# The first slab of the dense down product begun a stage early, and two slabs of the mixing stage run side by side

**Profiler page.** How to read it: one execution, slowest core, us unless ns; L and a number is a source line. 1 busy time by engine, 2 the same in 40 slices (tenths; PEclk the granted TensorE clock), 3 DMA queues, 4 the chain that set the end, 5 groups by cost and what they waited for, 6 DMA issues and landing times. The chain is left out here.

```text
span 4145.6 us, 42433 instructions
## 1 busy us (share of the span) xinstructions
PE 3763.9 (91%) x14816; PEld 2508.7 (61%) x14816; DVE 2716.0 (66%) x4486; ACT 1555.1 (38%) x2475; POOL 1023.4 (25%) x764
## 2 busy tenths in 40 slices
PE   8998989887777787788999999998999999999998
PEld 6886566332323333334678877867884857667885
DVE  3894667876766766777554467358644536566987
ACT  2454433222322322322244323446432324334775
POOL 0792032333333333333123443410000000000000
PEclk9998999999999999999999999999999999999999
DMA  4561068999999999999723365308859578796995
GB/s 182 172 182 56 26 220 310 399 420 415 416 416 415 416 414 419 414 416 416 290 90 91 97 225 192 93 29 353 320 184 401 218 290 349 267 387 229 380 379 205
DMA packets 189583, 1160.04 MB, mean 280 GB/s; under 512 B 20944, under 2 KB 20944, under 8 KB 76496
## 3 DMA queue, kind: packets, MB, share of 16 engines
q1 hardware_dynamic: 89232, 521.18, 33.9%
q0 software_dynamic: 76896, 548.44, 32.2%
q10 hardware_dynamic: 23264, 88.02, 5.9%
HBM read 1143.40 MB, written 14.16 MB: 279 GB/s over the span
## 5 line engine op out<-in xcount | busy, mean ns | idle before, releaser
L1895 PE MATMUL psum<-row,diag 128*128 128x512 f32 x1432 | 689.2, 626 | 201.1 <-ACT diag L1732 200.7
L1578 DVE CUSTOM_DVE_ANT_0 row<-row,psum 128x1024 f32<-128x1024 f32 x410 | 499.4, 1218 | 268.7 <-DMA row<-in_peer_uv,expert 268.0
L1895 PEld LDWEIGHTS psum<-row,diag 128*128 128x128 f32 x1432 | 270.5, 197 | 593.2 <-ACT diag L1732 304.2
L1557 POOL DMA_INDIRECT row<-in_peer_uv,expert x410 | 389.4, 950 | 714.4 <-DMA row<-in_peer_uv,expert 409.8
L3147 PE MATMUL psum<-exp_high,exp_xt 128*128 128x512 f32 x1056 | 420.5, 398 | 6.0 <-DVE exp_begun L3508 2.5
L1732 ACT ACTIVATE diag<-consts_sb,coef 128x128 f32<-128x128 f32 x446 | 157.9, 395 | 592.0 <-DVE coef L1586 589.7
L3147 PE MATMUL psum<-exp_high,exp_xlow 128*128 128x512 f32 x880 | 344.1, 391 | 0.0
L3104 POOL COPY exp_number<-moe_slot_token 128x1 uint32<-128x1 uint32 x14 | 4.6, 329 | 1059.1 <-PE psum L3123 1007.3
L3147 PEld LDWEIGHTS psum<-exp_high,exp_xt 128*128 128x128 f32 x1056 | 198.8, 188 | 50.2 <-issue 2.8
L1788 ACT ACTIVATE acts<-acts 128x2 f32<-128x2 f32 x255 | 51.3, 201 | 366.9 <-DVE acts L1578 366.9
L3178 PE MATMUL psum<-exp_high,exp_ht 128*128 128x512 f32 x480 | 187.7, 391 | 0.8 <-DVE exp_htlow L3463 0.8
(11 more groups left out here) (795 smaller groups left out, 8646.4 us busy)
## 6 DMA issues: line engine op xcount, KB each, us to landing
exp_wring_more<-in_moe SPq DMA_DIRECT2D x77, 1024.0 KB, 6.1
slab_ring<-in_w_in SPq DMA_DIRECT2D x116, 512.0 KB, 3.9
slab_ring<-in_moe SPq DMA_DIRECT2D x52, 1024.0 KB, 6.4
exp_wring<-in_moe SPq DMA_DIRECT2D x52, 1024.0 KB, 7.7
h<-in_moe SPq DMA_DIRECT2D x52, 1024.0 KB, 6.5
x<-in_moe SPq DMA_DIRECT2D x52, 1024.0 KB, 5.8
squares<-in_moe SPq DMA_DIRECT2D x52, 1024.0 KB, 6.0
exp_wring_last<-in_moe SPq DMA_DIRECT2D x26, 1024.0 KB, 6.8
```

The lines of the kernel that those rows point to most:

```text
L1557: pool.indirect_dma_start(out=s.pair[row % PAIRS], out_offset=None, in_=d["peer_uv"], in_offset=bass.IndirectOffsetOnAxis(ap=s.expert[:, g ...
L1578: dve.tensor_tensor_reduce(at, at, tokens[g // PH], 1.0, 0.0, ALU.mult, ALU.add, s.act[:, g % 2, j:j + 1]).then_inc(row_used.sem, 1)
L1895: mm = pe.matmul(sums[:, half * T:(half + 1) * T], s.diag[:, number[g, j] % DIAGS, :], v_part(g, j)[:, half * T:(half + 1) * T], start=fir ...
```

**Starting point.**

| what | value |
|---|---|
| time, median of 3 | 4145.96 us |
| the profiled execution: its own time, its span | 4147.42 us, 4145.6 us |
| TensorE busy over the span | 91% |
| VectorE, ScalarE, GpSimd busy | 66%, 38%, 25% |
| 573 to 612 us (mixing): TensorE busy, VectorE busy | 36.54, 31.98 of 39 us |
| 612 to 645 us (mixing): TensorE busy, VectorE busy | 33.00, 21.60 of 33 us |
| 2420 to 2426 us (dense down begins): TensorE busy, granted clock | 3.01 of 6 us, 0.66 |
| 2440 to 2560 us (dense down): TensorE busy, VectorE busy | 117.55, 103.55 of 120 us |

**Task.**

```
# first block, end of token_mixer
merged = sigmoid(ga) * y_att + sigmoid(gc) * y_conv      # y_att = attention output @ w_attn_o
xs = xs + g1 * (merged @ w_out)                          # both weights 1024 x 1024

# second block, dense layer, d_ff = 2816
def _dense_swiglu(u, w_gate, w_up, w_down):
    h = silu(u @ w_gate) * (u @ w_up)
    return h @ w_down
```

**Patch.** In `mix_out`, slabs 8 and 9 are worked side by side: TensorE waits until both are split, does chunks 0 to 6 of slab 8, then of slab 9, and then chunk 7 of each. The first four row fetches are issued after the rounding of the source instead of before.

In `dense_up`, ScalarE rounds the first down slab into `down_first` (laid over `crow`), and TensorE does its eleven high-by-high products at the end of the stage. `dense_down` goes on with the same bank: high by low, then, with the low part now made by VectorE, low by high. The condition is loaded into `crow` after that slab is used, and its Silu moves behind the rounding of slab 2.

```diff
 # mix_out, TensorE
-                for i in range(KT):
+                pair = [(base + KT + i) % SLOTS for i in range(2)]
+                pe.wait_ge(self.taken, base + KT - SLOTS + 2)
+                pe.wait_ge(slab_split.sem, slab_split.at(KT + 2))
+                for chunks in (range(KT - 1), range(KT - 1, KT)):
+                    for slot in pair:
+                        for k in chunks:
+                            pe.wait_ge(split.sem, split.at(KT + k + 1))
+                            at = slice(k * P, (k + 1) * P)
+                            for n, (w, x) in enumerate(((s.high, s.mhigh), (s.low, s.mhigh), (s.high, s.mlow))):
+                                mm = pe.matmul(self.bank[:, slot, :], w[:, slot % 2, at], x[:, k, :], start=k == 0 and n == 0, stop=k == KT - 1 and n == 2)
+                        if KT - 1 in chunks:
+                            mm.then_inc(self.slab_used, 1)
+                for i in range(2, KT):
                     pos = base + KT + i
                     pe.wait_ge(self.taken, pos - SLOTS + 1)
-                    self.fine(pe, s, KT, source=(s.mhigh, s.mlow), ready=None if i else KT)(pos % SLOTS, i).then_inc(self.slab_used, 1)
+                    self.fine(pe, s, KT, source=(s.mhigh, s.mlow), ready=None)(pos % SLOTS, i).then_inc(self.slab_used, 1)
 # mix_out, ScalarE
+                self.round_source(act, s, s.o)
                 for n in range(ROW_SLOTS):
                     self.fetch_row(act, s, self.d["ada"], columns, n)
-                self.round_source(act, s, s.o)
 # dense_up, TensorE
                 self.slabs(pe, SLOTS, N - SLOTS, self.fine(pe, s, SLOTS, ready=None))
+                pe.wait_ge(self.taken, base + N - SLOTS + 1)
+                pe.wait_ge(done.sem, done.at(HALF_FT))
+                pe.wait_ge(downed.sem, downed.at(1))
+                for k in range(HALF_FT):
+                    pe.matmul(self.bank[:, 0, :], s.down_first[:, k * P:(k + 1) * P], s.hidden[0][:, k, :], start=k == 0, stop=False)
 # dense_up, ScalarE
+                def round_down():
+                    pos = base + N
+                    act.wait_ge(self.landed[pos % SLOTS], 16 * (pos // SLOTS + 1))
+                    act.wait_ge(self.slab_used, base + SLOTS)
+                    act.activation(s.down_first[:], self.ring[pos % SLOTS][:, 0:HALF_FT * P], ACT.Copy).then_inc(downed.sem, 1)
...
+                    if i == N - 1:
+                        round_down()
                     act.wait_ge(self.slab_used, base + i + 1)
 # dense_down, SyncE
+                sp.wait_ge(self.slab_used, base + 1)
                 sp.dma_start(self.crow[:, 1, :], self.d["cond"][:, 2, :]).then_inc(second.sem, 16)
 # dense_down, TensorE
-                    pe.wait_ge(self.taken, base + i - SLOTS + 1)
                     if i == 0:
-                        pe.wait_ge(rounded.sem, rounded.at(1))
                         for k in range(HALF_FT):
-                            at = slice(k * P, (k + 1) * P)
-                            for n, x in enumerate((s.hidden[0][:, k, :], s.hidden[1][k])):
-                                pe.matmul(self.bank[:, 0, :], s.high[:, 0, at], x, start=k == 0 and n == 0, stop=False)
-                        pe.wait_ge(split.sem, split.at(1))
+                            pe.matmul(self.bank[:, 0, :], s.down_first[:, k * P:(k + 1) * P], s.hidden[1][k], start=False, stop=False)
+                        pe.wait_ge(first_low.sem, first_low.at(1))
                         for k in range(HALF_FT):
                             mm = pe.matmul(self.bank[:, 0, :], s.low[:, 0, k * P:(k + 1) * P], s.hidden[0][:, k, :], start=False, stop=False)
                         mm.then_inc(self.slab_used, 1)
                         continue
-                    pe.wait_ge(split.sem, split.at(i + 1))
+                    pe.wait_ge(self.taken, base + i - SLOTS + 1)
+                    pe.wait_ge(split.sem, split.at(i))
 # dense_down, ScalarE
-                for i in range(2):
-                    round_slab(i)
+                round_slab(1)
                 for n in range(ROW_SLOTS):
                     self.fetch_row(act, s, self.d["ada"], columns, n)
-                act.wait_ge(second.sem, second.at(16))
-                act.activation(self.crow[:, 1, :], self.crow[:, 1, :], ACT.Silu).then_inc(ready.sem, 1)
                 for i in range(2, N):
                     round_slab(i)
+                    if i == 2:
+                        act.wait_ge(second.sem, second.at(16))
+                        act.activation(self.crow[:, 1, :], self.crow[:, 1, :], ACT.Silu).then_inc(ready.sem, 1)
 # dense_down, VectorE, ahead of its row products
+                dve.tensor_tensor(s.low[:, 0, :], self.ring[base % SLOTS][:, 0:WIDTH], s.down_first[:].bitcast(F32), ALU.subtract).then_inc(first_low.sem, 1)
```

More of the change, by code:

```diff
@@ L2540, in dense_up @@
         made, halved, done = self.sig("hidden_made"), self.sig("hidden_rounded"), self.sig("hidden_split")
+        downed = self.sig("second_cond")
         N = 2 * FT
@@ L2591, in dense_up @@
             signal.close(FT)
+        downed.close(1)
         self.close_split(N)
@@ L2602, in dense_down @@
         second, ready = self.sig("second_cond"), self.sig("cond_ready")
+        first_low = self.sig("hidden_split")
         x_summed, averaged = self.sig("x_summed"), self.sig("averaged")
@@ L2636, in _ @@
             def _(pool):
-                for i in range(N):
-                    pool.wait_ge(rounded.sem, rounded.at(i + 1))
+                for i in range(1, N):
+                    pool.wait_ge(rounded.sem, rounded.at(i))
                     pool.tensor_tensor(s.low[:, i % 2, :], self.ring[(base + i) % SLOTS][:, 0:WIDTH], s.high[:, i % 2, :].bitcast(F32),
@@ L2687, in dense_down @@
         averaged.close(1)
-        rounded.close(N)
-        split.close(N)
+        rounded.close(N - 1)
+        split.close(N - 1)
+        first_low.close(1)
         self.used += N
@@ L3900, in build @@
                             s.third = (third[:, 0, :], third[:, 1, :])
+                            s.down_first = self.over("down_first", self.crow, [P, HALF_FT * P])
                             self.dense_up(s, vec("ln1_g"), vec("ln1_b"), self.vec("ln1_g", 0, KT), self.vec("ln1_b", 0, KT),
```

**Effect.** About level: a run takes 0.23% more time than it did.

| | before | with the change |
|---|---|---|
| time, median of 20 runs | 4148.5 us | 4158.57 us |
| lowest to highest | 4136.19 to 4159.27 | 4149.44 to 4166.48 |
| ratio | | 1.0023, 95% interval 1.0016 to 1.0031 |
| profiled execution, span | 4145.6 us | 4158.8 us |

The change costs about 10 us. The 20 runs put the kernel before at 4148.5 us, 2.5 above the median of three that the forecast started from. To find the loss I cut two stretches out of every trace, each between two events that stand in all the kernels. *Mixing* runs from the start of the last eviction of the attention stage to the first product of the block after mixing. *Down* runs from the start of the last product of the up stage to the first product of the block after down.

A forecast was written before the change was run, and what follows sets the result against it. Both places were taken as bound by TensorE, with VectorE close behind. Mixing +7 us (+4 to +10) and dense down -5 us (-3 to -6.7) gave net +2: 4148 us, range 4139 to 4157.

The forecast's parts named there:

- +2: Whole kernel: net of +7 us in mixing and -5 us in dense down, giving 4148 us.
- The pair waits for slab 9's low half, about 4 us of idle TensorE: Mixing, slabs 8 and 9: low half ready at 604.8; TensorE idles over 4 us, pair ends at 615.7, +2.1 us.
- the earlier start would help little: Mixing: slab 9's rounding needs slab 7's buffer and GpSimd serves merged chunk 6 first, so starting 1.8 us earlier gains little.
- The clock drops after this idle time, about 2 us: Mixing, first products of the pair: lowered TensorE clock, as after a 4.57 us idle in the dense stage; 2 us added.
- Slab 10 is split only after both slabs end, about 3.3 us: Mixing, after the pair: slab 10 is rounded (1.05 us) and split (2.41 us) only then, about 3.3 us of new waiting.
- The sum for mixing, +7: Mixing stage as a whole: a loss of 7 us, range +4 to +10.
- the terms of the sum (2.1, 2 and 3.3): Mixing: pair ending later (2.1 us), lowered clock (2 us) and new waiting before slab 10 (3.3 us).
- Fetching the rows later starts the stage up to 1.8 us sooner: Mixing start: four row fetches occupy ScalarE's queue 1.78 us before the rounding; slab 0 starts up to 1.8 us earlier.
- The dense layer gains 5 us: Dense down: slab 0 ends near 2426.7 instead of 2433.4, up to -6.7 us; kept at -5, range -3 to -6.7.
- the first one would begin 3 us later: Dense down: VectorE's first row product begins about 3 us later, since the condition is fetched after slab 0.
- The strongest way to the other side: Rival: VectorE's merging follows TensorE's earlier pace, clock stays up, both gains stand, 4138 us; chance of faster 0.08.
- split by 603: Mixing, within the strongest way to the other side: slab 9 is already split by trace time 603 us, against 604.8 forecast.

**Why the prediction was wrong.**

I had forecast 4148 us, in 4139 to 4157, and no difference worth the name, as the sum of a loss in mixing and a gain in the dense layer. It came out at 4158.57 us, slower by 0.23% than 4148.5. (The forecast started from 4145.96, the median of three runs; with the later median, +2 would have been 4150.5.) The sign of the loss in mixing was right, and its size too, though partly by luck; the gain in the dense layer, on which the balance hung, was not there. Stage times below are those of the mixing stage (from the last eviction of the attention stage to the first product behind mixing: 105.8 us before, 114.1 after) and of the down stage (from the last up product to the first product behind down: 131.2 before, 134.5 after). Where an untouched stage was read in several traces, it scattered by up to 2 us.

**The main cause is the wait in front of the pair of mixing slabs, with what it brings in its train.** The mixing edits alone made the kernel slower by a ratio of 1.0022 (about 9 us; 6 by the medians) and the mixing stage longer by 8.5 us (105.8 to 114.3). With one wait moved, so that slab 9's split is awaited before slab 9 and no longer before slab 8, the stage took 105.4 us and the kernel stood at 1.0003 of before. The dense edits alone came out at 1.0005 (0.9996 to 1.0015): no gain, and no loss that the totals can tell, though the down stage took 4.2 us more in the trace.

Point by point:

- *The pair waits for slab 9's low half, about 4 us of idle TensorE.* Right: 5.10 us, 4.69 in the kernel with the mixing edits alone. Slab 9's rounding needs the buffer of slab 7, and GpSimd takes the seventh merged chunk (chunk 6) first. That the earlier start would help little here was wrong: slab 9's low half was ready 2.9 us sooner after the eviction (51.2 us instead of 54.1).
- *The clock drops after this idle time, about 2 us.* Right: in the mixing edits alone the first products of the pair follow each other at 0.43 us instead of 0.23, the lower of the two levels (1.2 instead of 2.4 GHz). With the wait filled by other products the pair ran at a granted clock of 1.00 instead of 0.85 and took 14.3 us instead of 16.5: 2.2 us. The Trainium skill, "TensorE: Matmul & The Clock Gate", section "What's actually happening", says that the gate follows how busy the array has been and passes either half or all of the pulses. The traces agree: 0.427 us lie between products at the low level and 0.227 at the high one.
- *Slab 10 is split only after both slabs end, about 3.3 us.* Right: 3.06 us, and 3.05 even with the wait moved.
- *The sum for mixing, +7.* Measured +8.3, but two errors nearly cancel in it. Slab 10 began only 4.5 us later after the eviction than before (67.5 against 63.1), where the terms of the sum (2.1, 2 and 3.3) gave 7.4; the difference is the 2.9 us by which the low half of slab 9 came sooner. And 3.9 us were lost behind slab 10, of which the sum had nothing. I had left out this train. VectorE gets both results at once, ScalarE's fetches queue behind its row products, and ScalarE's first square comes late. TensorE waited 2.11 us more for that square, and its clock was low once more (granted 0.79 from 631 to 639 us). Slab 10 to the end of mixing took 669.83 - 623.24 = 46.6 us; before it took 656.46 - 613.74 = 42.7.
- *Fetching the rows later starts the stage up to 1.8 us sooner.* The start is right (2.39 us after the eviction against 4.21). What I had not seen: with the shorter wait for the first product (2.42 us instead of 4.24) the clock also stayed up. In the first 5.2 us of products the granted clock was 1.00, where it was 0.67 before, so that TensorE was ahead by 3.2 us at the end of slab 7 and not 1.8. With this edit alone it was still worth only 0.7 us of stage time (105.8 to 105.0), within the scatter of such a reading: the wait for the last merged chunk grew from 2.46 to 3.47 us, because VectorE's merging sets that moment, and behind the longer wait the granted clock was 0.75 for 6.8 us.
- ***The dense layer gains 5 us.* This is the step that failed.** Slab 0 of the down product did end 6.7 us sooner, yet the stage took 134.5 us instead of 131.2, and 135.4 with the dense edits alone; for the kernel with these alone the interval (0.9996 to 1.0015) leaves out the 3 to 6.7 us of gain that I had given. I had read that VectorE's last row product ended level with TensorE, and that the first one would begin 3 us later, and still kept most of TensorE's gain. The start was later than I had put it, 5.8 us (14.8 us after the last up product against 9.0): the condition is loaded only after slab 0 and takes 4.9 us from issue to landing (2438.0 to 2442.9), which my 3 us had no room for, and its Silu holds up the next fetches as well.

  I had also not asked what paces the stage once VectorE is behind. Before, TensorE did: an output tile took 15.0 us, its own 66 products. After, it took 15.95, for ScalarE rounds slabs in the same queue in which it waits to refill row buffers, and its rounding waited 81.1 us in all for VectorE's row products (6.1 before). In the trace after, TensorE ends by waiting 5.41 us for VectorE, and the low clock behind that wait costs about 1 us more.

  With the condition in a tile of its own and its Silu ahead of slab 2 the row products began 10.8 us after the last up product, an output tile took 15.03 us and the stage 126.5. By these stage times the late condition and Silu turned a gain of 4.7 us, close to the 5 of the forecast, into a loss of 3.4. In the total this is weaker: that kernel stood at 0.9995 (0.9986 to 1.0004) of before.
- *The strongest way to the other side* supposed that VectorE's merging moves up with TensorE. It did, by more than supposed: the low half of slab 9 was ready 51.2 us after the last eviction, against 54.1 before and the 52.3 that "split by 603" means. But TensorE came free sooner as well, at 46.2 (607.05 less the 5.10 of waiting) instead of 49.4, so the wait stayed.

The collisions of VectorE and GpSimd show here too. A row product takes 1.22 us alone and 4.25 us when it begins 0.1 us after a subtraction of GpSimd of 3.27 us, in the timeline of the kernel after:

```profile
2502.66 3.27 POOL L2665 TENSOR_TENSOR down_low<-slab_ring,down_high 128x1408 fp32r<-128x1408 f32 x1 [4.16 <-ACT down_high L2674]
...
2502.76 4.25 DVE L570 CUSTOM_DVE_ANT_0 squares<-squares,cond_rows 128x1024 f32<-128x1024 f32 x1
```

The Trainium skill, "SBUF — State Buffer", section "SBUF: two separate sides", says that these two engines share a port pair under an exclusive lock, which a VectorE operation with two inputs in SBUF also takes when GpSimd reads there, and that the one that comes second blocks until the instruction of the first is done. The trace agrees in size: the rest of the subtraction and a row product alone make 3.17 + 1.22 = 4.4 us. Row products of more than 2 us were 11 in the kernel after and 7 before, but 13 in the faster variant with the condition's own tile, so their number does not explain the stage.

Left open: whether the late start alone, without the Silu's new place behind slab 2, would have done as much, since the experiment changed both at once; and whether the whole change with both repairs would be faster than before, for no run has them together.

**What to carry to other kernels.**

Before working two units side by side, look at what the second one needs and when it becomes ready; waiting for it in front of the first gives up work that was already free to run, and two buffers released together leave the next unit without its preparation. When one engine's chain already ends level with the one that you speed up, work out its start, with the time that its first input takes to land, and its pace once nothing else holds it back: here a shared buffer, which delayed that input, went with the loss of the whole gain. A wait that is moved or shortened can change the clock behind it: compare the granted clock on both sides of an edit before counting a saving. An in-order queue that both prepares the next step and refills buffers hands the lateness of one on to the other.

**What the runs showed of the hardware that I had not expected.**

Where TensorE's clock was low moved from run to run in stages that no edit touched: the last 12 products of the attention stage took 5.42 us in the trace before and 8.28 after, and untouched mixing read 105.8 in one trace and 107.8 in another. Waits that differ little were followed by different clocks: behind 2.46 us of waiting for the last merged chunk the granted clock stayed at 1.00, behind 3.04 and 3.47 us (two other kernels, one trace each) it was 0.75 for nearly 7 us. The length of the wait alone does not decide it: behind the 3.06 us in front of slab 10 the clock stayed at 1.00. A filling product of 256 columns in float32 shows as two records of 0.22 us each: the 16 products (32 records) took 7.07 us, where I had planned with 4.
